# Second block's mixers: memory heads scored first, Fourier halves between scores, query rotation on GpSimd

**Profiler page.** One profiled execution on the slowest core, in us unless ns is written; L12 is line 12 of the kernel. 1 busy time (PEld: TensorE's weight loads), 2 busy tenths in 40 slices (PEclk: granted clock), 3 DMA queues, 4 the chain that ended last, 5 costly groups with the idle time before them and its releaser, 6 DMA issues. The chain is left out here.

```text
span 1975.6 us, 42703 instructions
## 1 busy us (share of the span) xinstructions
PE 1836.1 (93%) x18268; PEld 1611.0 (82%) x18268; DVE 1250.9 (63%) x2177; ACT 850.2 (43%) x1561; POOL 302.7 (15%) x341
## 2 busy tenths in 40 slices
PE   7999877878999999999999799999889999889997
PEld 5787437857688888888878699999689999789996
DVE  4574886677656424533757678746768656777753
ACT  4321576354423212222437345534654345564432
POOL 0201205234140000013003021012030012030001
PEclk9999988979999999999999799999999999999998
DMA  9752940020522323232420356554145466226553
GB/s 327 207 180 82 306 147 3 2 66 2 172 86 87 106 86 107 85 101 71 149 64 1 97 182 177 187 192 152 64 139 183 149 192 192 86 86 204 181 160 97
DMA packets 248982, 254.69 MB, mean 129 GB/s; under 512 B 6914, under 2 KB 247186, under 8 KB 248690
## 3 DMA queue, kind: packets, MB, share of 16 engines
q1 hardware_dynamic: 239214, 242.86, 38.7%
q10 hardware_dynamic: 8740, 8.51, 1.3%
q0 software_dynamic: 864, 0.98, 0.3%
HBM read 251.29 MB, written 1.05 MB: 128 GB/s over the span
## 5 line engine op out<-in xcount | busy, mean ns | idle before, releaser
L578 DVE TENSOR_TENSOR RING_rounded<-RING,SC_rounded 128x1024 fp32r<-128x1024 f32 (+2 forms) x390 | 460.0, 1221 | 236.4 <-ACT SC_rounded L571 235.9
L598 PE MATMUL bank<-OT_rounded,SC_rounded 128*128 128x256 f32 (+1 forms) x1808 | 574.2, 318 | 15.5 <-DVE HT_rounded L1173 6.8
L600 PE MATMUL bank<-OT_rounded,RING_rounded 128*128 128x256 f32 (+1 forms) x1808 | 570.5, 316 | 0.0
L599 PE MATMUL bank<-HT_rounded,SC_rounded 128*128 128x256 f32 (+1 forms) x1808 | 569.4, 315 | 0.0
L571 ACT ACTIVATE SC_rounded<-RING 128x1024 fp32r<-128x1024 f32 (+2 forms) x390 | 373.9, 1010 | 360.8 <-DMA RING<-in_l_mlp_w 186.4
L598 PEld LDWEIGHTS bank<-OT_rounded,SC_rounded 128*128 128x128 f32 x1808 | 343.5, 190 | 44.1 <-issue 9.0
L600 PEld LDWEIGHTS bank<-OT_rounded,RING_rounded 128*128 128x128 f32 x1808 | 342.1, 189 | 23.6
L599 PEld LDWEIGHTS bank<-HT_rounded,SC_rounded 128*128 128x128 f32 x1808 | 342.0, 189 | 23.1
L598 PE MATMUL bank<-PT_rounded,SC_rounded 128*128 128x256 f32 (+1 forms) x896 | 277.2, 309 | 5.3 <-DVE RING_rounded L578 5.3
L600 PE MATMUL bank<-PT_rounded,RING_rounded 128*128 128x256 f32 (+1 forms) x896 | 277.2, 309 | 0.0
L599 PE MATMUL bank<-PT_rounded,SC_rounded 128*128 128x256 f32 (+1 forms) x896 | 276.8, 309 | 0.0
(11 more groups left out here) (573 smaller groups left out, 2791.0 us busy)
## 6 DMA issues: line engine op xcount, KB each, us to landing
RING<-in_l_mlp_w SPq DMA_DIRECT2D x64, 1024.0 KB, 5.3
RING<-in_w_ffn_in SPq DMA_DIRECT2D x44, 1024.0 KB, 5.1
RING<-in_l_mod_w SPq DMA_DIRECT2D x32, 1024.0 KB, 6.8
RING<-in_l_w_in SPq DMA_DIRECT2D x25, 1024.0 KB, 5.9
RING<-in_w_ffn_out SPq DMA_DIRECT2D x16, 768.0 KB, 4.8
RING<-in_w_in SPq DMA_DIRECT2D x10, 1024.0 KB, 5.4
RING<-in_w_ffn_out SPq DMA_DIRECT2D x16, 640.0 KB, 5.0
PT<-in_l_mod_w SPq DMA_DIRECT2D x8, 1024.0 KB, 10.3
```

The lines of the kernel that those rows point to most:

```text
L578: net.nc.vector.tensor_tensor(low, whole, net.high4(s, m)[:, 0:self.w.kts[s], :].bitcast(F32), ALU.subtract).then_inc(self.split_ready, 1)
L598: net.nc.tensor.matmul(bank[:, tokens], high, x_high, start=start, stop=False)
L599: net.nc.tensor.matmul(bank[:, tokens], high, x_low, start=False, stop=False)
L600: return net.nc.tensor.matmul(bank[:, tokens], low, x_high, start=False, stop=stop)
```

**Old kernel.**

- time, median of 3 runs: 1978.57 us (1977.8 to 1980.57)
- profiled execution, its own time: 1977.43 us
- profiled execution, span of the trace: 1975.6 us
- busy: PE, DVE, ACT, POOL: 1836.1, 1250.9, 850.2, 302.7 us
- mean granted clock of TensorE: 0.97 of full speed
- first of the two mixing stages: starts at 1388.9 us of the span
- second of the two mixing stages: 1695.4 us to the first product of the output projection at 1735.1 us

**Computes.**

```python
zf, zq, zk, zv, zm = jnp.split(h @ w_in[l], splits, axis=-1)
# Fourier groups: 4 of 64 channels
spec = jnp.fft.fftn(ug, axes=(1, 3), norm='ortho').real
y_f = jnp.einsum('bsgc,gce->bsge', spec, w_fourier[l])
# window attention: 8 query heads, 2 key heads, |i - j| <= 128, with a sink
q, k = _rope(zq, positions), _rope(zk, positions)
y_a = softmax([q k^T / 8 masked, sink]) @ v
# memory attention: 4 heads over 256 memory rows, no rotation and no sink
y_m = softmax(zm km^T / 8) @ vm
y = concat([rms(y_f), rms(y_a), rms(y_m)]) @ w_out[l]
```

**Modification.** The memory heads' four scores come first, before any rotation. The first four rotations go to banks 4 to 7, the fifth to bank 0, so that the value transposes and the channel half of the transform wait for VectorE's `part` to leave those banks. The token half is cut in two and put between scores in banks 6 and 7. Three of TensorE's, ScalarE's and VectorE's loops over the pairs are written out by hand in a new order: the scores of the fifth pair (`score(4)`) stand ahead of the first two pairs' `spread` and `weigh`, and each `weigh` follows its `spread` directly. The two passes of `rope` over the four query tiles go to GpSimd (`on_pool`); the keys stay on VectorE. VectorE's splits of the second weight slot come after the keys. What ScalarE's helpers compute is as before; `take_channels` and `take_spectrum` are names for former loops.

```diff
         sem = lambda what: st.sem(f"mixers_{what}")
-        self.rotated, self.parted, self.roped = sem("rotated"), sem("parted"), sem("roped")
+        self.rotated, self.parted, self.roped = sem("rotated"), sem("parted"), sem("queries_roped")
+        self.keys_roped = sem("keys_roped")
...
 
+    def rotated_bank(self, n):
+        return self.net.ps[4 + n if n < 4 else 0][:, 0:LAT]
+
...
         def rotate(n):
             if n == 4:
-                pe.wait_ge(self.parted, 4)
-            nc.tensor.matmul(net.ps[min(n, 3)][:, 0:LAT], net.const(C_ROTB), net.PT[:, self.ROTATED[n], 0:LAT],
+                pe.wait_ge(self.exp_ready, self.exps_before[1])
+            nc.tensor.matmul(self.rotated_bank(n), net.const(C_ROTB), net.PT[:, self.ROTATED[n], 0:LAT],
                              start=True, stop=True).then_inc(self.rotated, 1)
 
         def score(pair):
             for u in (2 * pair, 2 * pair + 1):
-                if u < 4:
-                    pe.wait_ge(self.parted, u + 1 if u < 3 else 5)
-                elif self.has_sink(u - 4):
+                if u >= 4 and self.has_sink(u - 4):
                     pe.wait_ge(self.masked, u - 4 - 4 + 1)
-                else:
+                elif u >= 4:
                     pe.wait_ge(self.exp_ready, self.exps_before[u - 3])
+            if pair == 2:
+                pe.wait_ge(self.parted, 5)
+                pe.wait_ge(self.keys_roped, 1)
             if pair >= 2:
-                pe.wait_ge(self.roped, pair)
+                pe.wait_ge(self.roped, pair - 1)
             for t in range(2):
                 for u in (2 * pair, 2 * pair + 1):
                     q, k, _, _ = self.heads[u]
...
             pe.wait_ge(self.exp_ready, self.exps_before[u + 1])
             if u >= 2:
                 self.wait_copy(pe, u - 2)
+            else:
+                pe.wait_ge(self.v_copied, 2 * u + 2)
...
-        for n in range(4):
-            rotate(n)
+        score(0)
+        rotate(0)
+        rotate(1)
+        score(1)
+        rotate(2)
+        rotate(3)
         for a in range(2):
+            pe.wait_ge(self.parted, a + 1)
             for n, t in enumerate((7, 12, 13)):
                 last = nc.tensor.transpose(net.ps[4 + a][:, P * n:P * n + P], net.PT[:, t, P * a:P * a + P],
                                            net.const(C_IDENT))
             last.then_inc(self.v_turned, 1)
         for a in range(2):
+            pe.wait_ge(self.parted, a + 3)
             for t in range(2):
                 last = nc.tensor.matmul(net.ps[6 + a][:, 256 * t:256 * t + 256], net.PT[:, t, P * a:P * a + P],
                                         net.const(C_DFTC, 256), start=True, stop=True)
             last.then_inc(self.transformed, 1)
-        score(0)
         rotate(4)
-        pe.wait_ge(self.v_copied, 4)
-        pe.wait_ge(self.transform_taken, 2)
-        for t in range(2):
+        turn(0)
+        turn(1)
+        score(2)
+
+        def mix_tokens(t):
             for n in range(2):
                 for a in range(2):
-                    last = nc.tensor.matmul(net.ps[4 + t][:, 0:LAT], mem.spectrum_in[:, a, t, n, :],
+                    last = nc.tensor.matmul(net.ps[6 + t][:, 0:LAT], mem.spectrum_in[:, a, t, n, :],
                                             net.const(C_DFTS + (2 * n + a) * LAT, LAT),
                                             start=(n == 0 and a == 0), stop=(n == 1 and a == 1))
             last.then_inc(self.transformed, 1)
-        score(1)
+
+        pe.wait_ge(self.transform_taken, 2)
+        mix_tokens(0)
+        turn(2)
+        turn(3)
+        score(3)
+        mix_tokens(1)
+        turn(4)
+        turn(5)
+        score(4)
         for t in range(2):
             pe.wait_ge(self.transform_taken, t + 3)
             nc.tensor.matmul(net.ps[6 + t][:, 0:LAT], net.WF[:, self.layer, t, :], mem.spectrum[:, t, :], start=True,
                              stop=True).then_inc(self.transformed, 1)
-        for pair in range(self.N // 2):
-            if pair:
-                spread(pair - 1)
-            turn(2 * pair)
-            turn(2 * pair + 1)
-            if pair + 2 < self.N // 2:
-                score(pair + 2)
-            if pair:
-                weigh(pair - 1)
-            if pair in between:
-                between[pair]()
-        spread(self.N // 2 - 1)
-        weigh(self.N // 2 - 1)
+        for pair in range(2):
+            spread(pair)
+            weigh(pair)
+        turn(6)
+        turn(7)
+        score(5)
+        spread(2)
+        weigh(2)
+        turn(8)
+        turn(9)
+        spread(3)
+        weigh(3)
+        between[4]()
+        turn(10)
+        turn(11)
+        for pair in (4, 5):
+            spread(pair)
+            weigh(pair)
...
-        for u in range(self.N):
-            if u % 2 == 0 and u:
-                share(u // 2 - 1)
-            if not self.dve_copies(u):
-                copy(u)
-            if u % 2 == 0 and u + 2 < self.N:
-                if u:
-                    exps(u + 2)
-                exps(u + 3)
-            if u in between:
-                between[u]()
-            if u == self.N - 1:
-                share(self.N // 2 - 1)
-            if u % 2 == 1 and u >= 5:
-                square(u // 2 - 2)
-        between[self.N]()
-        square(self.N // 2 - 2)
-        square(self.N // 2 - 1)
+        exps(0)
+        exps(1)
+        for a in range(2):
+            act.wait_ge(self.v_turned, a + 1)
+            act.activation(mem.vtok[:, a, :], net.ps[4 + a][:, 0:P], ACT.Copy).then_inc(self.v_copied, 1)
+            act.activation(mem.mem_vtok[:, a, :], net.ps[4 + a][:, P:3 * P], ACT.Copy).then_inc(self.v_copied, 1)
+        take_channels(0)
+        exps(2)
+        take_channels(1)
+        exps(3)
+        copy(0)
+        take_spectrum(0)
+        exps(4)
+        exps(5)
+        copy(2)
+        take_spectrum(1)
+        exps(6)
+        for t in range(2):
+            act.wait_ge(self.transformed, t + 5)
+            act.activation(net.OT[:, t, 0:LAT], net.ps[6 + t][:, 0:LAT], ACT.Copy)
+            act.activation(self.squares[t], net.ps[6 + t][:, 0:LAT], ACT.Square).then_inc(self.transform_taken, 1)
+        exps(7)
+        share(0)
+        copy(4)
+        share(1)
+        exps(8)
+        exps(9)
+        copy(6)
+        square(0)
+        square(1)
+        share(2)
+        exps(10)
+        copy(8)
+        exps(11)
+        square(2)
+        share(3)
+        share(4)
+        copy(10)
+        between[10]()
+        share(5)
+        square(3)
+        between[12]()
+        square(4)
+        square(5)
...
-        def rope(n):
-            x = net.PT[:, self.ROTATED[n], 0:LAT]
+            nc.vector.tensor_tensor(mem.part[:, n, :], self.rotated_bank(n), mem.sin, ALU.mult).then_inc(self.parted, 1)
+
+        def rope_keys():
+            x = net.PT[:, self.ROTATED[0], 0:LAT]
             link(nc.vector.tensor_tensor(x, x, mem.cos, ALU.mult))
-            dve.wait_ge(self.parted, n + 1)
-            step = nc.vector.tensor_tensor(x, x, mem.part[:, n, :], ALU.add)
-            if n:
-                step.then_inc(self.roped, 1)
-            else:
-                link(step)
-                nc.vector.tensor_copy(mem.k_swapped[64:128], x[0:64])
-                nc.vector.tensor_copy(mem.k_swapped[0:64], x[64:128]).then_inc(self.roped, 1)
+            dve.wait_ge(self.parted, 1)
+            link(nc.vector.tensor_tensor(x, x, mem.part[:, 0, :], ALU.add))
+            nc.vector.tensor_copy(mem.k_swapped[64:128], x[0:64])
+            nc.vector.tensor_copy(mem.k_swapped[0:64], x[64:128]).then_inc(self.keys_roped, 1)
 
...
         weights.low(dve, 0, 0)
-        for n in range(4):
+        maxima(0)
+        part(0)
+        maxima(1)
+        for n in range(1, 4):
             part(n)
+        maxima(2)
+        maxima(3)
         weights.low(dve, 0, 1)
-        for m in range(2):
-            weights.low(dve, 1, m)
-        maxima(0)
-        rope(0)
-        maxima(1)
+        rope_keys()
         part(4)
-        rope(1)
-        maxima(2)
-        rope(2)
-        maxima(3)
-        rope(3)
-        for pair in range(self.N // 2):
-            if pair >= 2:
-                self.outputs(dve, pair - 2)
-            shares(pair)
-            if self.dve_copies(2 * pair + 1):
-                copy(2 * pair + 1)
-            if pair == 0:
-                rope(4)
-            if 2 * pair + 4 < self.N:
-                maxima(2 * pair + 4)
-                maxima(2 * pair + 5)
-        self.outputs(dve, self.N // 2 - 2)
+        weights.low(dve, 1, 0)
+        weights.low(dve, 1, 1)
+        shares(0)
+        copy(1)
+        maxima(4)
+        maxima(5)
+        shares(1)
+        copy(3)
+        maxima(6)
+        maxima(7)
+        shares(2)
+        maxima(8)
+        maxima(9)
+        copy(5)
+        self.outputs(dve, 0)
+        self.outputs(dve, 1)
+        shares(3)
+        copy(7)
+        maxima(10)
+        maxima(11)
```

(40 more changed lines are left out.)

**Effect.** The edit cost 0.66% of the run time.

| | before | after |
|---|---|---|
| time, median | 1978.18 us (8 runs) | 1991.97 us (8 runs, 1985.67 to 1999.05) |
| ratio | | 1.0066, 95% interval 1.0052 to 1.0081 |
| profiled execution, span | 1975.6 us | 1997.2 us |
| first mixing stage, first product to output projection | 40.2 us | 46.8 us |
| second mixing stage | 39.7 us | 47.7 us |

The change makes the kernel slower by about 13 us. The profiled execution after is the slowest of its eight. Its span is 21.6 us longer: the two stages account for 14.6 us, and the rest lies in parts that the change doesn't touch (the first of the two stages starts 4.8 us later, at 1393.7 us).

The account below looks back on a forecast made before the run. TensorE was taken as the mixing stages' limit, VectorE close behind. Its waits were to grow from 4.2 to 8.6 us per layer, about 8.8 us in all: 1978.6 + 8.8 = 1987.4; predicted 1987 us, range 1978 to 1994.

Parts of the forecast that it names:

- TensorE's work stays the same, so only its waits count: Both layers' mixing stages: TensorE's own work is unchanged; its 4.2 us of waits, twice, are all a new order can win.
- TensorE stands still for 4.2 us in each of the two stages before: Second layer's stage before: 2.5 us for softmax shares, 1.0 for the fifth rotation, 0.7 for ScalarE's last copy; counted twice.
- Each weighing waits for ScalarE's copy of the shares: Weighings of six pairs: about 0.45 us each, longer where ScalarE's queue has other work first; 5.2 us per layer.
- The third pair's scores wait 1.4 us for VectorE: Scores of the first two heads with a sink: 1.4 us per layer behind two 1.2 us splits, keys and last part.
- Smaller terms: TensorE's waits per layer: first spread behind Fourier copies 0.6 us, turning the fifth head 1.0, value transposes 0.4.
- VectorE, 3.4 us lighter, runs ahead and keeps ScalarE on time: Mixing stages: only hand-overs remain, 2.7 us per layer against 4.2, about 1975.6 us; faster by over 0.2% had chance 0.12.

**Why the prediction was right, and where it was short.**

The forecast was a slower kernel, 1987 us within 1978 to 1994; it measured 1991.97 us against 1978.18, a ratio of 1.0066 (1.0052 to 1.0081).

The main cause is the new order of the three queues. With it TensorE, which is the limit of these stages, stands still for 18.7 us in the two mixing stages together where it stood for 7.3. With the query rotation moved to GpSimd but the old order kept, the kernel took 1.0012 times the time before (0.9996 to 1.0028); with the new order as well 1.0066. Without any query rotation the new order still took 1.0042 (1.0028 to 1.0056), and with the rotation on VectorE 1.0084 (1.0059 to 1.0110). So the new order costs wherever the rotation is done.

- **TensorE's work stays the same, so only its waits count.** Right but for the clock. The two stages grew by 14.6 us in the profiled execution: 11.4 us more waiting and 3.0 us of work at the lower clock make 14.4.
- **TensorE stands still for 4.2 us in each of the two stages before.** The rows were of the second layer alone; in the first it stood for 3.2. So the forecast subtracted 1 us too much.
- **Each weighing waits for ScalarE's copy of the shares, since nothing stands between spread and weighing any more: 5.2 us a layer.** Right in mechanism and nearly in size: six waits, 4.7 us in each layer, 1.55 us the longest, behind the twelfth head's exponentials as forecast. They are half of all waiting after the change. Moving the third, fourth and fifth pair's spread ahead of other TensorE work cut them to 2.4 us a layer and shortened the two stages by 5.3 us.
- **The third pair's scores wait 1.4 us for VectorE, behind a weight split, the keys and the last part.** The step that was mis-sized. It measured 2.6 and 3.6 us. The part due to VectorE's new queue was nearly right, 1.6 and 1.8 us with the queries left unrotated; the rest, 1.0 and 1.7 us, came with GpSimd's passes. The forecast had taken these eight passes for free once they had left VectorE. In the second layer, while they ran, VectorE's passes over the keys took 0.95 and 0.83 us instead of 0.42, one copy 0.69 instead of 0.29 and a scaling of two maxima 0.59 instead of 0.17, together 1.8 us; in the first layer such a scaling and one pass over the keys took 1.0 us longer. The split ahead of the keys kept its 1.2 us, and a pass of GpSimd beside it took 1.8 us instead of 0.7. Left on VectorE in the new order, the rotation made this wait 2.3 and 2.5 us, and the stages were 14.3 us longer than before, against 14.6.
- **The clock was left out of the forecast.** After the 3.6 us wait the granted clock was 0.50 and three blocks of products took 6.9 us instead of 3.9: 3.0 us. With the queries left unrotated, the wait was 1.8 us and the clock stayed at 1.00. This and the item before it make most of the 5.3 us by which the two stages were shorter with the queries left unrotated. They are also most of what lies between the forecast of 8.8 us and the 14.6 us by which the stages of the profiled execution grew. How often the clock falls in the other executions, and so what it adds to the median's 13 us, no trace shows. That 1991.97 us still fell within the range is owed to the range's width: both errors go the same way.
- **Smaller terms.** The first spread waited 0.87 us behind the Fourier copies (0.6 forecast), the fifth head's transposes 1.34 us in the first layer and nothing in the second (1.0 forecast), the value transposes nothing that the trace lists (0.4 forecast).
- **VectorE, 3.4 us lighter, runs ahead and keeps ScalarE on time** was named as the way to the other side. VectorE did get lighter, but in the second stage it then waited 5.6 us for TensorE's weighings, ahead of the outputs. With the rotation on GpSimd and the old order kept, the lighter VectorE did cut TensorE's waits for the reciprocal shares from 2.5 to 1.1 us in the second layer; the longer wait for the fifth rotation's part, 3.3 us instead of 1.0, and a fall of the clock behind it took that back.

The Trainium skill, page "SBUF — State Buffer", section "Who interferes with whom", says that a VectorE instruction with two SBUF inputs contends with a GpSimd instruction that reads SBUF, and that one with at most one SBUF input outside the two-port modes does not. This trace agrees: a two-input pass went from 0.42 to 0.95 us and the products with one PSUM operand stayed at 0.42 us. The same section says that a reduction never contends on this chip. The trace agrees as well: 0.68 us each beside GpSimd, and 0.68 without it. Copies and scalings with their one input and their output in SBUF did get longer, as told above; in which mode they ran no trace shows.

How the 9.3 us that remain in the stages without a query rotation fall on each single move of the order was tried for three of the spreads alone, and beside GpSimd's passes; the other terms are read from the waits and were not undone one by one.

**What to carry to other kernels.**

On the engine that is the limit, two steps with another engine's copy between them need other work of that engine between them; a hand-written order that puts them side by side pays the hand-over each time, and the queue of the copying engine on top. Work moved to GpSimd is not free for VectorE: cost it by what VectorE has to do from SBUF to SBUF in the same stretch, short instructions included, and keep that stretch off the path to TensorE. A wait of TensorE can cost more than its length, through the clock granted behind it.

**What was not expected of the hardware.**

Beside GpSimd even an instruction of VectorE on two columns per partition can get long: the scaling of two maxima took 0.67 us in the first stage and 0.59 in the second, against 0.17 us without GpSimd. GpSimd's own passes took 0.72 us where they ran freely and 1.6 to 1.8 us beside VectorE's splits. The granted clock of TensorE fell to 0.50 behind waits of 3.55 us (as changed), 3.56 us (three spreads moved ahead) and 3.28 us (old order with GpSimd's rotation). With the rotation back on VectorE it fell behind a wait of 2.51 us, but as changed it did not behind the 2.61 us of the first layer: it did not follow the length of the last wait alone.
